# Gated linear attention: gate factors per block of 512 tokens in the projection phase; weight casts and bias tables in another order

**Trace summary.** How to read it: one execution, slowest core, us unless ns; L and a number is a source line. 1 busy time by engine, 2 the same in 40 slices (tenths; PEclk the granted TensorE clock), 3 DMA queues, 4 the chain that set the end, 5 groups by cost and what they waited for, 6 DMA issues and landing times.

```text
span 4304.5 us, 68365 instructions; the slowest of 8 cores (4285.9 to 4304.5 us)
## 1 busy us (share of the span) xinstructions
PE 3856.2 (90%) x19926; PEld 1680.2 (39%) x19926; DVE 1963.3 (46%) x4418; ACT 2016.9 (47%) x4422; POOL 29.4 (1%) x48
## 2 busy tenths in 40 slices
PE   4666999999999999999999989999998989999988
PEld 1222444343344434334343434344343434434334
DVE  1232455464355545454364546444354645444342
ACT  1232544546543454636544453645644453655631
POOL 1000000000000000000000000000000000000000
PEclk9877999999999999999999999999999999999999
DMA  9997344342354535252353534243343535244234
GB/s 172 161 179 173 99 128 147 102 146 87 109 157 137 148 122 153 83 173 89 99 166 119 167 109 157 89 160 97 105 157 121 158 98 178 87 126 140 79 127 137
DMA packets 486913, 563.85 MB, mean 131 GB/s; under 512 B 29231, under 2 KB 448255, under 8 KB 486564
## 3 DMA queue, kind: packets, MB, share of 16 engines
q1 hardware_dynamic: 458052, 533.43, 40.4%
q0 software_dynamic: 28512, 26.04, 5.6%
HBM read 548.76 MB, written 61.90 MB: 142 GB/s over the span
## 4 chain that ended last, share of the span: by engine, by line
PE 74%; ACT 7%; DVE 7%; issue 6%; DMA 5%; SPq 1%; DVEq 0%; ACTq 0%
PE ps L762 24%; PE ps L799 18%; PE ps L770 9%; PE ps L918 6%; PE ps L789 4%; PE ps L897 4%; DMA s_arena<-w_ada 3%; ACT s_Pt L1104 2%; PE ps L722 2%; PE ps L906 2%; ACT s_arena L1118 1%; ACT s_on L1083 1%; PE ps L818 1%; PE ps L749 1%; DMA toep<-s_x 1%
## 5 line engine op out<-in xcount | busy, mean ns | idle before, releaser
L762 PE MATMUL ps<-s_hT,s_wslot 128*128 128x512 bf16 x5632 | 1320.2, 386 | 38.1 <-ACT s_hT L988 24.9
L1104 ACT ACTIVATE s_Pt<-ps,s_nbias 128x512 bf16<-128x512 f32 (+3 forms) x1280 | 730.9, 625 | 476.4 <-PE ps L897 235.9
L799 PE MATMUL ps<-s_wslot,s_arena 128*128 128x512 bf16 x4096 | 933.0, 379 | 0.0
L762 PEld LDWEIGHTS ps<-s_hT,s_wslot 128*128 128x128 bf16 x5632 | 541.8, 99 | 674.4 <-issue 85.9
L1375 DVE TENSOR_TENSOR s_arena<-s_arena 128x512 bf16<-128x512 bf16 x512 | 217.1, 424 | 834.5 <-ACT s_arena L1118 833.1
L799 PEld LDWEIGHTS ps<-s_wslot,s_arena 128*128 128x128 bf16 x4096 | 397.8, 98 | 458.6 <-issue 0.2
L1118 ACT ACTIVATE s_arena<-ps 128x512 bf16<-128x512 f32 x512 | 306.7, 600 | 451.0 <-PE ps L762 449.5
L770 PE MATMUL ps<-s_wslot,s_hT 128*128 128x512 bf16 (+1 forms) x2048 | 400.0, 355 | 18.0 <-DMA s_wslot<-wb_in 18.0
L918 PE MATMUL ps<-s_Pt,s_Vint 128*128 128x512 bf16 (+3 forms) x1280 | 348.9, 354 | 7.5 <-ACT s_den L1114 4.0
L969 ACT ACTIVATE s_arena<-s_x 128x1024 bf16<-128x1024 f32 x128 | 135.3, 1057 | 461.6 <-DVE s_x L1280 246.5
L897 PE MATMUL ps<-s_Qt,s_Kt 64*128 64x512 bf16 (+3 forms) x1280 | 249.2, 356 | 44.4 <-ACT s_Pt L1104 41.0
(11 more groups left out here) (158 smaller groups left out, 3244.8 us busy)
## 6 DMA issues: line engine op xcount, KB each, us to landing
s_wslot<-wb SPq DMA_DIRECT2D x256, 1024.0 KB, 5.6
s_wslot<-wb_in SPq DMA_DIRECT2D x96, 1024.0 KB, 5.8
s_R<-x SPq DMA_DIRECT2D x128, 512.0 KB, 9.7
s_wslot<-wb_out SPq DMA_DIRECT2D x32, 1024.0 KB, 8.5
out<-s_x SPq DMA_DIRECT2D x64, 512.0 KB, 4.6
s_arena<-w_ada SPq DMA_DIRECT2D x12, 2048.0 KB, 29.6
wb<-w_ff POOLq DMA_DIRECT2D x16, 1024.0 KB, 98.1
wb_in<-w_in POOLq DMA_DIRECT2D x6, 1024.0 KB, 65.9
```

The source lines that it names most:

```text
L762: mm = e.matmul(ps[k][:, :], lhsT=wv(sl)[:, kc, c0:c0 + 128], rhs=hT[w][:, kc, :], start=(kc == 0), stop=(kc == 7))
L799: mm = e.matmul(ps[k][:, :], lhsT=uT[:, fc, tt * 128:(tt + 1) * 128], rhs=wv(sl)[:, fl, :], start=(fc == 0), stop=(fc == 31), skip_group_c ...
L1104: e.activation(out=Pt[:, (2 * st + par) % NPT, lo:TB], in_=ps[k][:, lo:TB], func=AF.Exp, bias=nbias[:, h:h + 1], scale=1.0).then_inc(free[ ...
```

**Old kernel.**

| what | value |
|---|---|
| median of 3 runs | 4305.5 us |
| the profiled execution, its own time | 4306.06 us |
| its span, slowest of 8 cores | 4304.5 us |
| TensorE busy (matmul) | 3856.2 us, 90% |
| VectorE busy | 1963.3 us, 46% |
| ScalarE busy | 2016.9 us, 47% |
| TensorE busy, first four of 40 slices, in tenths | 4, 6, 6, 6 |
| share of the DMA engines in use, same slices, in tenths | 9, 9, 9, 7 |
| projection phase at 2160 to 2232 us of the span | TensorE about full, VectorE about two thirds |

**Computes.**

```python
log_a = jax.nn.log_sigmoid((gg @ w_gla_gate[l] + b_gla_gate[l]).astype(jnp.float32)) / GLA_TAU
...
b = jnp.cumsum(g, axis=3)
b_last = b[:, :, :, -1:, :]
b_ref = b[:, :, :, C // 2 - 1:C // 2, :]
att = jnp.einsum('bhnid,bhnjd->bhnij', q * jnp.exp(b - b_ref), k * jnp.exp(b_ref - b))
att = jnp.where(causal, att, 0.0)
o_intra = jnp.einsum('bhnij,bhnjv->bhniv', att, v)
kv = jnp.einsum('bhncd,bhncv->bhndv', k * jnp.exp(b_last - b), v)
decay = jnp.exp(b_last[:, :, :, 0, :])
...
o_inter = jnp.einsum('bhncd,bhndv->bhncv', q * jnp.exp(b), s_before)
```

**Modification.** The gate projection (`gg`) and the gate matmul (`gz`) move to the front. Softplus, cumulative sums (now by VectorE's scan along the tokens) and the exponentials are made there for a whole block (`gz`, `gz2`, `gz3`), in a part of `arena` that the MLP does not use then. The query and key groups are multiplied by these factors as they leave PSUM (`qk`). The keys by token, which were a second projection (`kt`), come from transposes of the scaled keys (`kct`). The steps that are left of a GLA chunk have other ticks. At the start, the casts wait for slices of `w_ada`, the 16 columns of the gate are cast fourth, and the bias tables are made in the list of items after the first four slices, four of them between the groups of the first query projection; the slices from the fifth on go to other buffers.

```diff
-GLA_STEPS = ((0, 0), (1, 2), (2, 4), (3, 5), (5, 5), (4, 7), (9, 7), (6, 7), (8, 8), (7, 10))
+GLA_STEPS = ((3, 0), (5, 0), (4, 2), (9, 2), (6, 2), (8, 3), (7, 5))
...
-        self.items.append(("tables",))
...
+        for h in range(4):
+            self.tab(h)
...
+    def tab(self, h):
+        for half in range(2):
+            self.bank(("tab", h, half), (4, 5, 6, 7)[h % 2 * 2 + half])
+        self.items.append(("tab", h))
...
+                if n == 0:
+                    self.tab(4 + i)
...
+            s = self.wslot(("in", 1536, 16))
+            self.group("gg", n, 0, s)
...
+                    if ch == 0 and tt == 0 and here:
+                        self.gz(n)
                     if ch == 0 and tt in (1, 3) and here:
+                        add(("gz2" if tt == 1 else "gz3", n))
+                    if ch and tt in (1, 3) and here:
                         add(("bnd" if tt == 1 else "bnd8", n))
-                    if ch and tt == 1 and here:
-                        self.take(("bb", n), "A")
-                        add(("bb", n))
...
+                if i < 2 and not prev:
+                    add(("gz2" if i == 0 else "gz3", n))
+                if i == 2:
+                    self.take(("bb", n), "A")
+                    add(("bb", n))
             s = self.wslot(("in", 0, 512))
             for i in range(4):
                 self.group("qk", n, i, s)
             if prev:
                 self.tp(f, 1, 0, None)
-            for i in range(4):
-                self.group("kt", n, i, s)
-            if prev:
                 self.tp(f, 1, 1, None)
-            s = self.wslot(("in", 1536, 16))
-            self.group("gg", n, 0, s)
+            for hb in range(2):
+                self.take(("kct", n, hb), "A")
+            add(("kct", n))
         else:
             for half in range(2):
                 self.tp(f, 1, half, None)
...
+    def gz(self, n):
+        for blk in range(2):
+            self.take(("gz", n, blk), "A")
+        self.items.append(("gz", n))
...
+    kA = R[:, 2, 0:512].bitcast(BF16).rearrange("p (k t) -> p k t", t=TB)
+    kC = R[:, 2, 512:1024].bitcast(BF16).rearrange("p (a n) -> p a n", n=256)
+    gsp = arena[:, 2048:3072]
+    kCT = arena[:, 2048:2560].bitcast(BF16).rearrange("p (k t) -> p k t", t=TB)
+    cum = arena[:, 3072:4096]
+    eA, eK, eB, eC = [arena[:, i * 1024:(i + 1) * 1024] for i in range(4, 8)]
...
+    wst = [w.rearrange("p (k n) -> p k n", k=8) for w in (arena[:, 0:4096], arena[:, 4096:8192], x1f, arena[:, 4096:8192])]
...
-                    e.dma_start(out=wst[:, j % 2], in_=w_ada_v[:, :, j * 512:(j + 1) * 512]).then_inc(ada_in[j % 2], 16)
-                elif it[0] == "tables":
-                    for h in range(8):
-                        e.wait_ge(gtab_s, 2 * h + 2)
-                        e.dma_start(out=A(toep, h * TOEPN, [[LT, 128], [1, LT]]), in_=Gtabs[h % 4]).then_inc(tw[h], 16)
-                    e.dma_start(out=gout_bc[:], in_=A(g_out_d, 0, [[0, 128], [1, 512]])).then_inc(bcast_in, 16)
-                    e.dma_start(out=gfin_bc[:], in_=A(g_fin_d, 0, [[0, 128], [1, D]])).then_inc(bcast_in, 16)
-                    e.dma_start(out=b31bc[:], in_=A(relb_d, 31 * 8, [[0, 128], [1, 8]])).then_inc(bcast_in, 16)
+                    if j == 4:
+                        for h in range(8):
+                            e.wait_ge(tw[h], 16)
+                    if j == 5:
+                        freed(e, ("qk", 0, 3))
+                    e.dma_start(out=wst[j % 2 if j < 4 else 2 + j % 2], in_=w_ada_v[:, :, j * 512:(j + 1) * 512]).then_inc(ada_in[j % 2], 16)
+                elif it[0] == "tab":
+                    h = it[1]
+                    e.wait_ge(gtab_s, 2 * h + 2)
+                    e.dma_start(out=A(toep, h * TOEPN, [[LT, 128], [1, LT]]), in_=Gtabs[h % 4]).then_inc(tw[h], 16)
+                    if h == 3:
+                        e.dma_start(out=gout_bc[:], in_=A(g_out_d, 0, [[0, 128], [1, 512]])).then_inc(bcast_in, 16)
+                        e.dma_start(out=gfin_bc[:], in_=A(g_fin_d, 0, [[0, 128], [1, D]])).then_inc(bcast_in, 16)
+                        e.dma_start(out=b31bc[:], in_=A(relb_d, 31 * 8, [[0, 128], [1, 8]])).then_inc(bcast_in, 16)
...
-            for c0, n in ((2064, 512), (1552, 512), (2576, 512), (1024, 512), (512, 512), (0, 512), (1536, 16)):
+
+            def cast_w_in(c0, n):
                 e.dma_start(out=wb_in.ap()[:, c0:c0 + n], in_=w_in_d.ap()[:, c0:c0 + n]).then_inc(cast_in[c0], 16)
+
+            def slices_in(j):
+                e.wait_ge(ada_in[0], 16 * (j // 2 + 1))
+                if j:
+                    e.wait_ge(ada_in[1], 16 * ((j + 1) // 2))
+
+            slices_in(1)
+            cast_w_in(2064, 512)
+            slices_in(3)
+            cast_w_in(1552, 512)
+            cast_w_in(2576, 512)
+            cast_w_in(1536, 16)
+            for c0 in (1024, 512, 0):
+                cast_w_in(c0, 512)
             for h in range(8):
                 e.wait_ge(tw[h], 16)
...
             for i in range(2):
+                slices_in(5 + i)
                 e.dma_start(out=wb_out.ap()[:, i * 512:(i + 1) * 512], in_=w_out_d.ap()[:, i * 512:(i + 1) * 512]).then_inc(cast_out[i], 16)
             for i in range(8):
+                slices_in(min(6 + i, 11))
                 e.dma_start(out=wb_1.ap()[:, i * 512:(i + 1) * 512], in_=w_ff1_d.ap()[:, i * 512:(i + 1) * 512]).then_inc(cast_1[i], 16)
...
-                elif kind in ("kt", "gv", "gr", "V"):
...
-                    c0, n = (256, 256) if kind == "kt" else (0, 512)
                     for kc in range(8):
-                        mm = e.matmul(ps[k][:, 0:n], lhsT=hT[0][:, kc, tt * 128:(tt + 1) * 128], rhs=wv(sl)[:, kc, c0:c0 + n], start=(kc == 0), stop=(kc == 7))
+                        mm = e.matmul(ps[k][:, :], lhsT=hT[0][:, kc, tt * 128:(tt + 1) * 128], rhs=wv(sl)[:, kc, :], start=(kc == 0), stop=(kc == 7))
...
-                    if step == 0:
+                    if step == 3:
+                        k = begin(e, ("ba", c))
                         if tt == 0:
-                            e.wait_ge(wg_in, 32)
-                            freed(e, ("gg", g, 0))
-                        k = begin(e, ("bz", c))
-                        e.matmul(ps[k][:, 0:256], lhsT=ggT[0:17, csl], rhs=wg[0:17, :], start=True, stop=True).then_inc(full[k], 1)
-                    elif step == 1:
-                        k = begin(e, ("bc", c))
-                        e.wait_ge(lg_s, c + 1)
-                        e.matmul(ps[k][:, 0:256], lhsT=cf[:, 384:512], rhs=Lg[:], start=True, stop=True).then_inc(full[k], 1)
-                        k = begin(e, ("bt", c))
-                        for blk in range(2):
-                            mm = e.matmul(ps[k][:, blk * 128:(blk + 1) * 128], lhsT=Lg[:, blk * 128:(blk + 1) * 128], rhs=cf[:, 256:384], start=True, stop=True)
-                        mm.then_inc(full[k], 1)
-                    elif step == 3:
-                        k = begin(e, ("ba", c))
-                        e.wait_ge(gla_p, 6 * c + 6)
+                            freed(e, ("qk", g, 3))
                         for h in range(4):
...
+                elif kind == "gz":
+                    g = it[1]
+                    e.wait_ge(wg_in, 32)
+                    freed(e, ("gg", g, 0))
+                    for blk in range(2):
+                        k = begin(e, ("gz", g, blk))
+                        e.matmul(ps[k][:, :], lhsT=wg[0:17, blk * 128:(blk + 1) * 128], rhs=ggT[0:17, :], start=True, stop=True).then_inc(full[k], 1)
+                elif kind == "kct":
+                    g = it[1]
+                    freed(e, ("qk", g, 3))
+                    for hb in range(2):
+                        k = begin(e, ("kct", g, hb))
+                        for i in range(4):
+                            tt, blk = 2 * hb + i // 2, i % 2
+                            mm = e.matmul(ps[k][:, i * 128:(i + 1) * 128], lhsT=kCT[:, blk, tt * 128:(tt + 1) * 128], rhs=ident_b, start=True, stop=True)
                         mm.then_inc(full[k], 1)
...
+                elif kind == "gz":
+                    g = it[1]
+                    if g > 1:
+                        ready(e, ("f2", g - 2, 1, 3))
+                    else:
+                        ready(e, ("am", 11 if g else 3))
+                    for blk in range(2):
+                        k = ready(e, ("gz", g, blk))
+                        e.activation(out=gsp[:, blk * 512:(blk + 1) * 512], in_=ps[k][:, :], func=AF.Exp, scale=-1.0).then_inc(free[k], 1)
+                    freed(e, ("gz", g, 0))
+                    freed(e, ("gz", g, 1))
+                    e.activation(out=gsp, in_=gsp, func=AF.Ln, bias=1.0, scale=1.0).then_inc(lg_s, 1)
+                elif kind == "gz3":
+                    g = it[1]
+                    e.wait_ge(cum_s, 4 * g + 4)
+                    if g:
+                        freed(e, ("bkv", 4 * g - 1))
```

(147 more changed lines are left out.)

56 lines of the change are left out of this document (18 added, 38 removed).

**Estimate beforehand.** TensorE, busy for 90% of the span, was taken as the bound; 137 us of work plus 100 and 60 us of waits, less 48 us given back, made 249 us off 4305.5 us: 4060 us expected, 8 in 10 between 3980 and 4150.

**Outcome.** New time over old: 0.9588, so faster.

The changed kernel takes 4127.8 us (median of 4 runs, 4125.9 at the lowest) against 4303.8 us of the kernel before. The ratio is 0.9588, with a 95% interval of 0.9573 to 0.9604: 176 us or 4.1% faster.

The account below looks back on a forecast made before the run.

Parts of the forecast that it names:

- the gain in the ticks: In the tick phase: float32 gate sums (43.9 and 41.8 us) go, and 100 of 135 us of TensorE waits are saved.
- the key projection: Second projection of the keys: removing its 58.5 us of TensorE work was counted as all on the path.
- VectorE's share: Projection phase: twelve passes, scans and subtractions add 12 us a block; a quarter shows in 16 blocks, 48 us back.
- the start: Kernel start: TensorE waits 41.1 us for tables and 55.2 us for w_ada slices; 60 of 96 us counted as saved.
- The transposes that replace the projection: Eight transposes of 128 columns per block come in, estimated at 7 us of TensorE time for all 128.
- the quarter: Projection phase: a quarter of VectorE's added 12 us was to show in each of 16 blocks.
- The way to the slower side that the forecast named: VectorE limits the projection phase, 272 us exposed, and late casts stall the first MLP 60 us: 4400 us; over 2% slower, 0.02.

**Why the forecast held, and which of its terms did not.**

The forecast was 4060 us, in a range of 3980 to 4150 us; 4128 us was measured. Direction and range held, but 176 us came where 249 us were summed, and every part of the sum was off: the gain in the ticks was 86 us larger than forecast, and the key projection, VectorE's share and the start came out 58, 58 and 60 us worse. That the time still lies in the range is in part luck, since the errors have opposite signs.

The main cause of the gain is the block-wide front of the gated linear attention (GLA): alone, with the old start, it gives a ratio of 0.9594 (0.9573 to 0.9614), as much as the whole change with 0.9588. The new start alone gives 1.0004 (0.9988 to 1.0020). A block of 512 tokens has a projection phase and then the ticks, in which attention and the GLA chunks run between the MLP matmuls of the block before. The front shortens the ticks by 18.1 us (175.6 to 157.5 us, core 0) and lengthens the projection phase by 7.0 us (72.2 to 79.2 us). Fifteen blocks have both beside the MLP: -272 + 106 = -166 us, next to 159 us by which the span of core 0 fell (4285.9 to 4126.7 us). In the mean of the eight cores it fell by 179 us (4297.3 to 4118.5 us).

*The ticks: right, and sized too low.* The forecast took 86 us for the float32 gate sums and 100 of 135 us of waits for the GLA chain, the rest to come back as waits for the softmax exponentials: 186 us, where 272 us came. Nothing came back. The waits of 78.9 and 55.9 us went whole, the small gate matmuls (17.6 us) left the ticks, and the wait for the exponentials fell from 41.0 to 22.7 us. A likely reason, which no run tests by itself, is that the chain's work no longer stands between them: in the ticks of a block ScalarE is busy for 87.8 us instead of 96.2 us and VectorE for 69.3 us instead of 79.4 us. With the float32 sums these are 256 us over the whole span. The mean granted clock in the ticks also rose, from 0.99 to 1.00; the rest is not assigned.

*The second key projection: wrong.* The forecast counted its 58.5 us of TensorE work as path ("all of it on the path"). Put back into the changed kernel with nobody using it, 59.6 us of matmuls cost nothing: 4116.5 to 4127.6 us, as against 4125.9 to 4128.6 us. In the changed kernel TensorE waits at this very place, 84.3 us in 15 blocks, for VectorE to empty the PSUM banks of the query and key groups; with the projection back, 32 us of waits are left there. The step that failed is to take work of the busiest engine for time without asking what would stand beside it after the change. Here it is the twelve passes of VectorE, which the same forecast priced apart: with the projection gone, TensorE only comes earlier to a wait that VectorE ends. The transposes that replace the projection, put at 7 us, measure 16.5 us of TensorE's time. Whether the projection was on the path in the kernel before, where two copies stood in place of the twelve passes, no run shows.

*VectorE's share: right in kind, too small.* The query and key groups now leave PSUM in twelve passes that multiply them by the gate factors, and scans and subtractions came in. The forecast put this at 12 us of VectorE's time in each block, a quarter of it to show, 48 us in all. The 12 us were right (42.7 to 54.6 us busy in a projection phase); the quarter was not. The phase became 106 us longer (15 x 7.0), although the key projection (3.66 us a block) and a wait of 31.8 us in all for the softmax bound left it, with a wait of 16.5 us for the block mask in its place. What counts is not the load of VectorE in the phase. With the value groups' eviction taken from VectorE (2.7 us a block) the kernel took 4115.7 to 4130.9 us and the phase became 0.6 us shorter, and with the transposes of the MLP input put ahead of the query and key groups the wait only moved (83 us, 4116.8 to 4128.4 us). What counts is the chain at the end of the phase. The output gate goes to and fro between ScalarE and VectorE through one buffer, 3.00 us a group, which holds VectorE back until about 1.6 us after the first query group is ready in a block at 2137 to 2149 us of the span (the four groups take 7.07 us from 2137.50 us, so the first is ready after a quarter of it, and VectorE begins on it at 2140.90 us); then comes the run of twelve passes. A second buffer took 2.5 us a block off the phase, and four passes of 0.65 us fewer took 2.1 us off.

The clock makes such a wait dearer. In that block the granted clock is 1.00 before the wait and 0.66 in the ten microseconds that follow, so part of them at 1.2 instead of 2.4 GHz; with the key projection put back in the wait it is 0.83. In the mean of the 14 projection phases it is 0.98 before, 0.94 in the changed kernel and 0.98 with the key projection back. With it back, TensorE's busy time in a phase rises by 2.8 us (68.6 to 71.4 us) for 4.0 us of matmuls (59.6 us in 15 blocks); from these I estimate that the lower clock costs about 1 us a block. Kernel after, core 0 (us, PE, PEld, DVE, ACT, POOL busy; clock, DMA share, GB/s):

```profile
2140.00:2150.00 10.00, 6.69 (x61) 4.10 (x58) 9.91 (x17) 1.69 (x3) 0.00 (x0) 1.00 0.74 233
2150.00:2160.00 10.00, 8.85 (x44) 3.90 (x43) 4.05 (x10) 5.28 (x14) 0.00 (x0) 0.66 0.01 2
2160.00:2170.00 10.00, 9.95 (x57) 4.52 (x57) 3.88 (x14) 6.04 (x18) 0.00 (x0) 1.00 0.34 105
```

The same block with the key projection put back, core 0:

```profile
2150.00:2160.00 10.00, 9.66 (x46) 4.23 (x47) 3.29 (x10) 5.32 (x18) 0.00 (x0) 0.83 0.01 2
```

The Trainium skill describes this in "TensorE: Matmul & The Clock Gate", section "HAM oscillation — how this bites in real kernels", for waits for DMA: such a wait between stretches of matmuls makes the stretch behind it start at the lower clock again. The trace agrees for a wait that VectorE ends, with the 0.66 above.

*The start: wrong.* The forecast counted 60 of the 96 us that TensorE waited for the bias tables and for w_ada slices. Nothing was won: the new start alone has the ratio 1.0004. The tables' wait of 41 us is gone, but the first cast, held back for two slices, now costs 31 us at one stroke, and the casts of w_out and of the first MLP weights, held back for later slices, leave the DMA engines at a share of 0.53 between 100 and 200 us, where the kernel before had 1.09, and at 1.03 between 400 and 470 us, where it had 0.35. Kernel before, core 0:

```profile
100.00:200.00 100.00, 63.69 (x254) 25.67 (x258) 20.60 (x40) 19.41 (x30) 6.74 (x9) 0.76 1.09 167
400.00:470.00 70.00, 69.28 (x363) 35.05 (x366) 35.05 (x55) 28.23 (x49) 0.00 (x0) 0.97 0.35 108
```

The first MLP eviction comes at 476 us after and 480 us before in the mean of the eight cores (479 and 474 us on core 0). Two waits that stand in a list can't both be taken off when the same transfers end them: with the waits of the casts of w_out and of the first MLP weights taken out the gap filled and the time did not fall (4130 to 4177 us), and with 11 MB of w_ada less to move the first MLP eviction came 30 us earlier in the mean of the eight cores. That this start is set by its transfers is shown; how much by their amount and how much by their order is open.

The way to the slower side that the forecast named, VectorE as the limit of the projection phase, came true in part: TensorE does wait for VectorE there, but for the last chain of the phase and not for its load, and the phase grew by 7.0 us a block instead of the 17 us a block of that sum.

**What to carry to other kernels.**

Before work of the busiest engine is counted as a gain, look at what will stand next to it after the change: if another engine's passes end there, the work would have been covered by them, and its removal turns into a wait (here 59.6 us of matmuls that cost nothing). Load that moves into another phase should be priced by the last chain of that phase, not by the engine's busy share: a buffer handed to and fro between two engines made the passes ahead of its end nearly free (0.6 of 2.7 us a block) and the passes behind it dear (2.1 of 2.6 us a block). In a start that is bound by transfers, reordering moves the waits about; look for the share of the DMA engines before the waits are added up.

**What the runs showed of the hardware.**

A VectorE pass over 64 of 128 partitions takes as long as one over all: 686 ns for 64x512 (a scalar_tensor_tensor) and 686 ns for 128x512 (a tensor_tensor), both from PSUM. So the split of the query products into two halves of the partitions doubles their cost, by an estimate from these two rows. The scan over 512 columns takes 1208 ns, 1.76 times such a pass.

The Trainium skill says in "DVE: opcode table, instruction layouts, handler registers and perf-mode slots", section "6. Datapath and trigger behaviour", that the built-in scan runs at half throughput. The trace comes near to it, with the 1208 ns above.
